# A hybrid encoder step: modulations in column groups, masks in PSUM, a norm in two engines, and rounding on ScalarE

### What is the reference?

```python
mod = silu(c) @ w_ada + b_ada                 # 6 vectors of 1024: shift, scale, gate, twice
h = rms_norm(x) * (1 + sc1) + sh1
a_in, b_in, q, k, v, qi, ki, wi, gl = split_cols(h @ w_in)
a = a_in[:, :D] * sigmoid(a_in[:, D:])        # GLU, then a causal depthwise conv of 31 taps
y_a = silu(layer_norm(dwconv(a))) @ w_pa
y_b = (u * spatial_gate(layer_norm(v))) @ w_pb          # u, v from gelu(b_in)
score = sum_h wi[h] * relu(qi[h] . ki)        # indexer: the 256 best visible keys (48 for the sample)
y_c = attention over the keys chosen @ w_pc
x = x + g1 * ((gates . (y_a, y_b, y_c)) @ w_o)
h2 = rms_norm(x) * (1 + sc2) + sh2
x = x + g2 * (relu(h2 @ w_1 + b_1)**2 @ w_2 + b_2)
```

### What was edited?

Four parts, and some renamed semaphores:

1. The modulations of the GLU stage. The two vectors are padded with zeros to 32 columns (`cpad`) and are the stationary operand; 256 columns of w_ada are streamed. Chunk k and k + 4 add up in the 32 PSUM partitions 32k to 32k + 31. ScalarE copies the 128 x 256 result to `msb`; after the next product `fold` sums the four groups with `sel` and puts channels back on partitions, in `aux[:, 1]`. The DMA of `wmod` takes 4 chunks of 256 columns in place of 8 of 128.
2. ScalarE rounds the weights in the GLU stage, GpSimd makes only the remainder.
3. `tie` lies in PSUM (`aux`), and the scan takes a constant one as its second operand.
4. In the second norm VectorE writes the refined root to PSUM and multiplies by it, into two tiles in turn; ScalarE applies gain and shift and rounds.

```diff
@@ SyncE
             def load_wmod(i, j):
                 if not isinstance(i, int) or i:
-                    sp.wait_ge(ada_mm, 2 * i + (ADA1 + j - 1))
-                sp.dma_start(wmod[j][:, :, :], v_ada[:, :, bass.ds(2 * P * i + (MOD1 + j) * P, P)]).then_inc(wmod_ld[j], 16)
+                    sp.wait_ge(ada_mm, 2 * i + (ADA1 - 1))
+                sp.dma_start(wmod[j][:, :, :], v_ada[:, KT // 2 * j:KT // 2 * (j + 1), bass.ds(2 * P * i + MOD1 * P, 2 * P)])\
+                    .then_inc(wmod_ld[j], 16)
@@ GpSimd, GLU stage
             with pool.Fori(0, KT) as i:
                 for j in range(2):
-                    split_pair(N_GLU + 2, i, j)
+                    pool.wait_ge(w_hi, 2 * i + (N_GLU + 3 + j))
+                    nc.gpsimd.tensor_tensor(wlo[:, (N_GLU + j) % 2], raw[:, (N_GLU + j) % 2],
+                                            whi[:, (N_GLU + j) % 2].bitcast(F32), ALU.subtract).then_inc(w_split, 1)
@@ ScalarE, GLU stage
+            act.wait_ge(w_split, N_GLU + 2)
             with act.Fori(0, KT) as i:
-                act.wait_ge(prod, 2 * i + (N_GLU + 1))
-                act.wait_ge(glu_done, i + 1)
-                nc.scalar.activation(chunks(stage(2)), product(N_GLU % 2), ACT.Copy).then_inc(ev_act, 1)
-                act.wait_ge(prod, 2 * i + (N_GLU + 2))
-                nc.scalar.activation(chunks(stage(3)), product((N_GLU + 1) % 2), ACT.Sigmoid).then_inc(ev_act, 1)
+                for j in range(2):
+                    act.wait_ge(prod, 2 * i + (N_GLU + j + 1))
+                    round_tile(N_GLU + 2, i, j)
+                    if j == 0:
+                        act.wait_ge(glu_done, i + 1)
+                    nc.scalar.activation(chunks(stage(2 + j)), product((N_GLU + j) % 2),
+                                         (ACT.Copy, ACT.Sigmoid)[j]).then_inc(ev_act, 1)
+                    act.wait_ge(ada_mm, 4 * i + (ADA1 + 2 * j + 1))
+                    nc.scalar.activation(msb[:, :], aux[:, 0, 0:2 * P], ACT.Copy).then_inc(mod_cp, 1)
@@ ScalarE, second norm
-            root_and_hi(xb, KT)
+            nc.scalar.activation(chunks(stage(2)), product(1), ACT.Ln, bias=eps[:, 0:1]).then_inc(rt_ln, 1)
+            act.wait_ge(rt_ln, 2)
+            nc.scalar.activation(stage(3), stage(2), ACT.Exp, scale=-0.5).then_inc(rt_ok, 1)
+            act.wait_ge(h_ok, KT)
+            for k in range(KT):
+                h = 1 + 3 * (k % 2)
+                act.wait_ge(xn_ok, k + 1)
+                if k > 1:
+                    act.wait_ge(h_lo, KT + k - 1)
+                for g, (a, b) in enumerate(((0, SEQ), (SEQ, NT))):
+                    ins = nc.scalar.activation(st[:, h, a:b], st[:, 2 * (k % 2), a:b], ACT.Identity,
+                                               bias=mod[:, g, M_SH2 + k:M_SH2 + k + 1], scale=gain2[:, g, k:k + 1])
+                ins.then_inc(h_ok, 1)
+                act.wait_ge(h_ok, KT + k + 1)
+                nc.scalar.activation(xb[:, 0, k, :], stage(h), ACT.Copy).then_inc(h_hi, 1)
@@ VectorE, prologue
+            own.mark(nc.vector.reduce_sum(sel[:, :], ident[:, :].rearrange("p (j c) -> p c j", j=4)[:, 0:2, :], AX_X))
+            own.mark(nc.vector.memset(cpad[:, :, :], 0.0))
+            own.settle()
+            dve.wait_ge(par_ok, 4)
+            own.mark(nc.vector.tensor_copy(cpad[:, :, 0:2], cT[:, :, :].rearrange("p g k -> p k g")))
@@ VectorE, masks
-                tie, rank, more = st[0:r, 2, 0:w], st[0:r, 3, 0:w], s_cnt[0:r, u:u + 1]
+                tie = aux[0:r, :, :].rearrange("p b n -> p (b n)")[:, 0:w]
+                rank, more = st[0:r, 3, 0:w], s_cnt[0:r, u:u + 1]
...
-                step(nc.vector.tensor_tensor_scan(rank, tie, tie, 0.0, ALU.add, ALU.max))
+                step(nc.vector.tensor_tensor_scan(rank, tie, one[0:r, 0:1].broadcast_to([r, w]), 0.0, ALU.add, ALU.mult))
@@ VectorE, second norm
-            normalise(x1T, 1, gain2, M_SH2)
+            dve.wait_ge(rt_ok, 2)
+            step(nc.vector.scalar_tensor_tensor(chunks(stage(0)), product(1), EPS, chunks(stage(3)), ALU.add, ALU.mult))
+            step(nc.vector.scalar_tensor_tensor(stage(0), stage(0), -0.5, stage(3), ALU.mult, ALU.mult))
+            nc.vector.scalar_tensor_tensor(product(0), chunks(stage(0)), 1.5, chunks(stage(3)), ALU.add, ALU.mult)\
+                .then_inc(rt_fine, 1)
+            dve.wait_ge(rt_fine, 1)
+            for k in range(KT):
+                if k > 1:
+                    dve.wait_ge(h_ok, KT + k - 1)
+                nc.vector.tensor_tensor(chunks(stage(2 * (k % 2))), chunks(x1T[:, k, :]), product(0), ALU.mult).then_inc(xn_ok, 1)
+            dve.wait_ge(xn_ok, KT)
@@ TensorE
-            def modulate(i, j):
-                pe.wait_ge(wmod_ld[j], 16 * i + 16)
-                for k in range(KT):
-                    last = nc.tensor.matmul(aux[:, 0, bass.ds(4 * i + 2 * j, 2)], wmod[j][:, k, :], cT[:, :, k],
-                                            start=(k == 0), stop=(k == KT - 1))
+            def modulate(n):
+                for j in range(2):
+                    pe.wait_ge(wmod_ld[j], 16 * n + 16)
+                    if j == 0:
+                        wait(pe, mod_cp, n)
+                    for k in range(KT // 2):
+                        last = nc.tensor.matmul(aux[32 * k:32 * (k + 1), 0, 0:2 * P], cpad[:, KT // 2 * j + k, :],
+                                                wmod[j][:, k, :], start=(j == 0), stop=(j == 1))
+                last.then_inc(ada_mm, 1)
+
+            def fold(n):
+                pe.wait_ge(mod_cp, n + 1)
+                for h in range(2):
+                    last = nc.tensor.matmul(aux[:, 1, bass.ds(4 * n + 2 * h, 2)], msb[:, P * h:P * (h + 1)], sel[:, :],
+                                            start=True, stop=True)
                 last.then_inc(ada_mm, 1)
@@ TensorE, GLU stage
                     if first and j == 0:
                         pe.wait_ge(hist_ok, 1)
-                    for half in range(2):
-                        modulate(2 * i + j, half)
+                    else:
+                        fold(2 * i + (j - 1))
+                    modulate(2 * i + j)
...
+            fold(2 * KT - 1)
```

More of the change, by code:

```diff
@@ L196, in hybrid_stream_step @@
         kiwi = put("kiwi", [P, TT + 1, KIW], offset=o_q1)
-        wmod = [put(f"wmod{j}", [P, KT, P], offset=o) for j, o in enumerate((o_dist, o_q1))]
+        wmod = [put(f"wmod{j}", [P, KT // 2, 2 * P], offset=o) for j, o in enumerate((o_dist, o_q1))]
+        msb = put("msb", [P, 2 * P], offset=o_dist + 4 * SEQ)
         par = put("par", [P, R_N])
@@ L206, in hybrid_stream_step @@
         wdwT = put("wdwT", [P, KT, CONV_W])
+        o_ctail = at[0]
         ctail = put("ctail", [P, KT, 2, HIST])
+        cpad = put("cpad", [P, KT, 32], offset=o_ctail)
+        sel = put("sel", [P, 2])
         wi = put("wi", [P, TT + 1, IH])
@@ L827, in round_tile @@
                 nc.scalar.activation(whi[:, (n0 + j) % 2], raw[:, (n0 + j) % 2], ACT.Copy).then_inc(w_hi, 1)
+            act.wait_ge(w_split, N_GLU + 2)
+            with act.Fori(0, KT) as i:
+                for j in range(2):
[7 more added lines that the diff above has]
+                    nc.scalar.activation(msb[:, :], aux[:, 0, 0:2 * P], ACT.Copy).then_inc(mod_cp, 1)
+            act.wait_ge(sc_add, NSC)
             def tap_product(q, m):
@@ L1151, in refine, with normalise @@
                 nc.vector.scalar_tensor_tensor(out, t, 1.5, y, ALU.add, ALU.mult).then_inc(done, 1)
-            def normalise(src, nth, gain, shift):
-                dve.wait_ge(rt_ok, nth + 1)
-                if nth:
-                    step(nc.vector.scalar_tensor_tensor(chunks(stage(0)), product(1), EPS, chunks(stage(3)), ALU.add, ALU.mult))
-                    refine(stage(0), stage(3), stage(3), rt_fine)
-                    dve.wait_ge(rt_fine, 1)
-                for k in range(KT):
-                    if nth:
-                        wait(dve, h_ok, KT * nth + k if k else 0)
-                        step(nc.vector.tensor_tensor(stage(0), src[:, k, :], stage(3), ALU.mult))
-                    scaled = stage(0) if nth else src[:, k, :]
-                    wait(dve, h_lo, KT * nth + k - 1 if k > 1 else 0)
+            def normalise(src, gain, shift):
+                for k in range(KT):
+                    wait(dve, h_lo, k - 1 if k > 1 else 0)
                     out = 1 + 3 * (k % 2)
                     for g, (a, b) in enumerate(((0, SEQ), (SEQ, NT))):
-                        ins = nc.vector.tensor_scalar(st[:, out, a:b], scaled[:, a:b], gain[:, g, k:k + 1],
+                        ins = nc.vector.tensor_scalar(st[:, out, a:b], src[:, k, a:b], gain[:, g, k:k + 1],
                                                       mod[:, g, shift + k:shift + k + 1], ALU.mult, ALU.add)
@@ L1316, in _ @@
             dve.wait_ge(ada_mm, ADA1 + MODS - MOD1)
-            modulation(aux[:, 0, 0:2 * (MODS - MOD1)], MOD1, MODS, 4, gain2, M_SC2, R_GN2)
```

(7 more changed lines are left out.)

18 lines of the change are left out of this document (9 added, 9 removed).

### Where does the old version spend its time?

How to read it: one execution, slowest core, us unless ns; L and a number is a source line. 1 busy time by engine, 2 the same in 40 slices (tenths; PEclk the granted TensorE clock), 3 DMA queues, 4 the chain that set the end, 5 groups by cost and what they waited for, 6 DMA issues and landing times.

```text
span 2793.7 us, 37464 instructions
## 1 busy us (share of the span) xinstructions
PE 2576.3 (92%) x14370; PEld 2422.4 (87%) x14370; DVE 1318.0 (47%) x2203; ACT 643.9 (23%) x776; POOL 1263.8 (45%) x627
## 2 busy tenths in 40 slices
PE   7798979999999996868789999999599999999998
PEld 7698949999999996866445799999499999999998
DVE  1512269998999996625567202211721221122212
ACT  2212561111344332421445200000211001100100
POOL 3532302333798754550222356555455544554552
PEclk7798988999999998985799999999799999999999
DMA  7112202333222232213200266541011111111112
GB/s 265 33 50 71 85 18 69 90 90 105 78 92 86 94 94 66 92 39 101 62 15 12 80 197 226 161 159 44 23 31 46 49 49 34 45 53 41 34 45 83
DMA packets 258065, 217.21 MB, mean 78 GB/s; under 512 B 10529, under 2 KB 236931, under 8 KB 257725
## 3 DMA queue, kind: packets, MB, share of 16 engines
q1 hardware_dynamic: 222164, 127.29, 15.5%
q10 hardware_dynamic: 35817, 88.84, 9.2%
HBM read 163.90 MB, written 52.20 MB: 77 GB/s over the span
## 4 chain that ended last, share of the span: by engine, by line
PE 77%; DVE 9%; issue 5%; POOL 4%; ACT 3%; DMA 2%; SPq 0%; DVEq 0%; ACTq 0%; POOLq 0%
PE acc L1649 65%; PE aux L1670 2%; PE acc L1930 2%; DVE mx L1511 1%; POOL st L617 1%; DVE score L1259 1%; PE acc L1617 1%; DVE st L1168 1%; PE acc L1881 1%; PE acc L1661 1%; PE acc L1905 1%; POOL wlo L582 1%; PE acc L1876 1%; DVE probs L1507 1%; DVE st L1507 1%
## 5 line engine op out<-in xcount | busy, mean ns | idle before, releaser
L1649 PE MATMUL acc<-xa,whi 128*128 128x364 f32 x4176 | 1064.1, 337 | 11.2 <-DVE st L1387 4.9
L1649 PEld LDWEIGHTS acc<-xa,whi 128*128 128x128 f32 x4176 | 764.2, 194 | 13.7 <-issue 11.1
L1649 PE MATMUL acc<-xa,wlo 128*128 128x364 f32 x2088 | 701.1, 336 | 0.0
L529 POOL TENSOR_TENSOR whi<-raw,one 128x1024 fp32r<-128x1024 f32 (+2 forms) x169 | 272.0, 1609 | 704.4 <-PE acc L1649 514.5
L1649 PE MATMUL acc<-xb,whi 128*128 128x364 f32 x2160 | 535.8, 329 | 3.7 <-POOL wlo L532 3.7
L1649 PEld LDWEIGHTS acc<-xa,wlo 128*128 128x128 f32 x2088 | 405.2, 194 | 0.0
L1649 PE MATMUL acc<-xf,whi 128*128 128x364 f32 x1536 | 382.0, 330 | 6.3 <-issue 6.3
L1649 PEld LDWEIGHTS acc<-xb,whi 128*128 128x128 f32 x2160 | 383.9, 189 | 4.0 <-POOL wlo L532 4.0
L532 POOL TENSOR_TENSOR wlo<-raw,whi 128x1024 fp32r<-128x1024 f32 (+2 forms) x169 | 351.0, 2077 | 13.2
L1649 PE MATMUL acc<-xb,wlo 128*128 128x364 f32 x1080 | 355.2, 329 | 0.0
L1649 PEld LDWEIGHTS acc<-xf,whi 128*128 128x128 f32 x1536 | 273.0, 189 | 6.6 <-issue 6.6
(11 more groups left out here) (262 smaller groups left out, 2941.5 us busy)
## 6 DMA issues: line engine op xcount, KB each, us to landing
raw<-in_w_in_dram SPq DMA_DIRECT2D x72, 512.0 KB, 4.0
wmod<-in_w_ada_dram SPq DMA_DIRECT2D x32, 512.0 KB, 4.6
raw<-in_w_dram SPq DMA_DIRECT2D x32, 512.0 KB, 4.0
raw<-in_w_dram SPq DMA_DIRECT2D x64, 256.0 KB, 2.8
gate_d<-st ACTq DMA_DIRECT2D x24, 546.0 KB, 2.8
st<-gate_d ACTq DMA_DIRECT2D x24, 546.0 KB, 4.6
m_d<-st ACTq DMA_DIRECT2D x16, 546.0 KB, 3.6
st<-m_d ACTq DMA_DIRECT2D x16, 546.0 KB, 5.6
```

The costliest lines, as they stand in the source:

```text
L529: nc.gpsimd.tensor_tensor(whi[:, s, 0:k, 0:m], part, one[:, 0:1].unsqueeze(2).broadcast_to([P, k, m]), ALU.mult).then_inc(w_hi, 1)
L1649: last = nc.tensor.matmul(acc[0:m, s, c, 0:CW], w[:, s, k, 0:m], x[:, half, k, CW * c:CW * (c + 1)], start=(k == 0 and p == 0), stop=(k == ...
```

### How long did it take before?

| | before |
|---|---|
| median of 3 runs | 2796.11 us |
| profiled execution | 2795.88 us, span 2793.7 us |
| mean granted TensorE clock | 0.925 |
| TensorE matmul busy | 2576.3 us (92%) |
| VectorE busy | 1318.0 us (47%) |
| ScalarE busy | 643.9 us (23%) |
| GpSimd busy | 1263.8 us (45%) |
| HBM | 77 GB/s over the span |

### What was predicted before the run?

TensorE, busy 92% of the span, was taken to bound the kernel, with VectorE's chain ending together with it ahead of the layer norm. 2795.88 - 49.6 (to layer norm) - 11.5 (second norm) = 2734.8 us; range 2717 to 2768.

### Faster or slower?

Change in run time: -2.7%.

The changed kernel takes 2717.95 us (median of 4, 2716.29 to 2723.61) against 2796.09 (2789.97 to 2796.74) for the kernel before, run beside it: ratio 0.9729, 95% interval 0.9709 to 0.9749. It is faster by 78 us; 61 were forecast. The profiled execution took 2716.72 us (span 2714.9).

What follows compares the result with a forecast made beforehand.

Steps and rivals of the forecast that it cites:

- the two chains: Ahead of the layer norm: TensorE's and VectorE's work end together, so a gain on one alone is worth little.
- Only neighbours can pair: GLU modulations: of 16 column-group instructions only neighbours overlap, so they take 9 slots, 1.93 us per modulation.
- the stall of 0.25 per period: GLU stage: TensorE's fold waits for ScalarE's msb copy, delayed by weight loads, 0.25 us on average per period.
- the second rival: GLU modulations: all four column groups together, period 13.6, tail_cp holds TensorE 8 us; 2726 us; 15%.
- The fifth rival: GLU modulations: in series, no small weight load overlaps; period 19.2, layer norm 23 us later, 2807 us; 2%.
- The fourth: GLU modulations: column-group work itself runs at 1.2 GHz, in series; period 20.9, layer norm 51 later, 2835 us; 4%.
- The burst estimate: VectorE's search: GpSimd bursts delay its small steps; shorter bursts cut the loss from 42 to 22 us.
- The sixth rival: VectorE's search gains nothing: tail_cp at 699, third gate tile at 702.5, 14 us of TensorE stall, 2748 us; 4%.
- the fixed part of a tile: VectorE's masks: 1.65 us for each of seven tiles, beside 7.25 ns a column, 44 us in all.
- some 20: Masks in PSUM: of 36 us saved only some 20 count, as VectorE has 16 to spare against TensorE.
- The first rival: GLU modulations: column groups run in series; period 16.15, stage end 687, layer norm at 1083, 2759 us; 23%.
- The third: GLU stage: TensorE's clock still falls behind each modulation, 16 x 1.6 = 26 us back, 2761 us; 12%.

Runs made afterwards that it cites:

- the second execution of the changed kernel: The changed kernel run again with no edit, on one chip beside a variant with the last fold moved behind the first gate product: 2717.6 us.

### Why was the prediction right, and which of its terms were off?

The direction, the two chains, TensorE as the one that ends last ahead of the layer norm, and the place of every gain were as forecast. The size was 17 us short, nearly all from one term. 2718 lies inside the range (2717 to 2768) by 1 us only, and two of the four executions lie below it, so that it lies inside is partly luck.

**Part 1.** "Only neighbours can pair" was wrong: four groups run side by side, 1.00 us per modulation instead of 1.93. 16 x 0.93 = 15 us, and the stall of 0.25 per period didn't show: 4 more. (In the second execution of the changed kernel one of 15 periods has 0.86 more, the others none.) The product (12.04 for 12.08), the fold (0.43) and the clock (no loss) were right, and so was 2.8 for the first product: 425.9 + 2.8 + 16 x 13.50 = 644.7, measured 644.3. That is the second rival's period of 13.6, to which I had given 15%. The Trainium skill states it ("TensorEngine Tiling (Array Packing)", Key Properties: tiles execute loads and matmuls independently); I set it aside because no row of the kernel before showed column groups. The measured 1.07, 1.92 and 3.64 us agree with it. The Trainium skill's other rule, cited in the prediction, that weight loads overlap with matmuls only when the row groups differ ("TensorE: Matmul & The Clock Gate", Part 3), doesn't hold here as it stands: all 16 instructions use the same rows, with weights loaded for each (0.11 us a load, 1.7 in all), and end within 1.07 us. The same section also lets a load into a background weight buffer go ahead; whether that is what happens here, no run shows. The fifth rival falls with it. The fourth falls with the period of 13.5.

The second rival's 8 us of waiting at tail_cp, though, didn't come. The tile was there at 674.8 and TensorE wanted it at 674.6. The search ended at 670.0, three us earlier than I had it, and the end of the stage cost TensorE 4.6 us more than forecast (2.55 of waiting for the copy and a slow clock behind it, against 1.5). From 644.4 to the end of the last u product it is 389.8 us, where I had 386.9: these 4.6, the 0.3 of waiting, and 2.0 less for the other 30 products, which took 11.98 each. My 12.04 was 385.4 / 32, and I had misread the line: it shows 384.55 us busy for all 2304 matmuls, so the last u product of the kernel before ended at 1085.4 and not at 1086.2. So the u stage ended at 1034.2 instead of 1050, 15.8 earlier: 18.7 won in the stage, 2.9 lost behind it.

**Part 2.** Forecast 23 us of a shorter search; from the kernel before to the changed one it is 25.6, all of it in the three small steps (64.7 us to 39.1). With the rounding back on GpSimd in the changed kernel the search is 15.6 longer and the run 22.8. How a burst meets the steps depends on the rest of the schedule: without the rounding the three steps take 29 to 40 us in the kernels here, with it 55 to 65. The burst estimate also gave the steps' excess: 22 us left, measured 39.1 less 31 x 0.63 (their time with GpSimd idle, as in the prediction) = 20. The sixth rival, that the search gains nothing, falls.

**Part 3.** The masks' own length was nearly right (44 forecast, 41.5 measured). The difference is the fixed part of a tile: I put 1.65 us, but the two tiles of the earlier trace rows give 3.74 - 384 x 0.00625 = 1.34, and with that the sum is 41.4. The layer norm started 8.7 us behind the last u product, as forecast. What was wrong is their worth. I put "some 20" of the masks' 36 on the path; without them the changed kernel is 57 us slower. Two things are in that number: TensorE's chain ended 15.8 us earlier than I had it, so that more of VectorE's excess counts, and masks in SBUF would not have taken the 80 us of the earlier trace rows in the new schedule but 101.5, since GpSimd would have been busy beside all of them. I took a duration from the old schedule for a case in the new one. It did not touch the forecast of the time, which contains only the masks in PSUM. The Trainium skill ("SBUF — State Buffer", Who interferes with whom) says that a VectorE instruction with two SBUF inputs contends with GpSimd's reads; here the 512-column scan is 2.58 us with both inputs in SBUF beside GpSimd and 1.22 with one in PSUM, which agrees. The last step of a tile has one SBUF input and slows too: at 384 columns it takes 2.66 us in the run with part 3 undone, 0.36 in the kernel before with GpSimd idle, and 0.56 with its input in PSUM.

**Part 4.** Forecast 11.5, measured 12.1 in the trace, in both directions; the 16 by the medians hold differences of stages that the part doesn't touch. 2.65 us per chunk forecast, 2.70 measured.

**The first rival**, in series, was built with one column group: 2762.7 us and a layer norm at 1085.9 (with a GLU stage that began 4.4 us later than in the changed kernel's execution), for 2759 and 1083 in the text. **The third**, a clock that falls behind the column groups, is excluded by the 1.00 through and behind both 1.07 and 3.64 us of them.

**How the parts add.** Undone one by one they are worth 50, 23, 57 and 16 us, 145 in all, for a change that gains 78. Alone, the masks gain 17 (2797.99 to 2781.41) and the modulations lose 15 (2795.44 to 2810.34); the other two were not run alone. TensorE's and VectorE's chains end close together: a part that shortens one is stopped by the other, and any of parts 1 to 3 taken out leaves some of the others' gain without effect.

### What carries over to other kernels?

Where two chains end together, cost a change on both and take the earlier end only as far as the other lets it; the value of one part, alone or undone, says little of its value in the set. When a change moves work in time, don't carry over the duration of an instruction that shares a port with another engine: ask what will now run beside it. Thin f32 work on TensorE (few output rows) is worth trying on 32-column weights in all four column groups with the wide operand streaming, which here saved both its own time and the clock behind it. And before comparing places in two traces, count them from a common event: here the stage in question began up to 7 us apart.
